# A fused attention and mixture-of-experts layer: six accumulator banks for queries and keys, one value block moved, a square root at the start, 36 short products in front

### What does this kernel compute?

```python
h = rms_norm(x, norm_mix)
qkv = (h @ w_in).reshape(B, S, 3, 16, 64)
q = rms_norm_f32(qkv[:, :, 0], q_gain)
k = rms_norm_f32(qkv[:, :, 1], k_gain)
v = qkv[:, :, 2]
# three dilated causal branches of q, k, v, joined by their softmax weights
x = x + attention(q, k, v) @ w_out
h = rms_norm(x, norm_ffn)
# each token: best of 8 groups, best 2 of its 8 experts
x = x + sum(gate * (silu(h @ w_gate[e]) * (h @ w_up[e])) @ w_down[e])
```

### What does the change do?

Queries and keys rotate through six banks (0, 1, 4, 5, 2, 3) in place of four, and TensorE waits for the unit six places earlier; the first two value units wait for the query and key units that held banks 2 and 3. The second step of the value block and the turning of the last key unit stand ahead of the second scores, where they stood behind them. ScalarE takes the square root of a constant 1 first of all, in a scratch location that is written again later. TensorE begins with 36 products of 128 x 128 two-byte ones into bank 3, whose contents are not used.

```diff
--- before.py
+++ after.py
@@ -123,7 +123,7 @@
         REGION = 4096
         PAR = -(-PARAMS // 8) * 8
         LOGITS_PAST = 160
-        STATISTICS = 6 * TILES + 3 * 16 + 1 + 2 * TILES * HEADS
+        STATISTICS = 6 * TILES + 3 * 16 + 1 + 2 * TILES * HEADS + 1
         SMALL = PAR + 3 * 512 + LOGITS_PAST + STATISTICS
         ring_sb = ctx.enter_context(nc.sbuf_tensor("ring", [P, (RING + 1) * PIECE], F32))
         regions = ctx.enter_context(nc.sbuf_tensor("regions", [P, 4 * REGION], F32))
@@ -276,6 +276,7 @@
         head_rstd = take(16).rearrange("p (b n) -> p b n", b=2)
         token_rstd = head_rstd
         qk_scale = take(1)
+        plain_one = take(1)
         neg_max = take(TILES * HEADS)
         row_sum = take(TILES * HEADS)
         row_inv = row_sum
@@ -300,6 +301,7 @@
         extra_in = sem("extra_in")
         ring_in = [sem(f"ring_in{s}") for s in range(RING)]
         tables_ready = sem("tables_ready")
+        one_set = sem("one_set")
         pool_step = sem("pool_step")
         qk_scale_ready = sem("qk_scale_ready")
         ssq_done = sem("ssq_done")
@@ -380,6 +382,7 @@
         COMBINE_BANK = (7, 5)
         LAG = 3
         MIXES = 4 * TILES
+        WARM = 36
 
         def where(n):
 
@@ -391,7 +394,7 @@
 
         def proj_bank(u):
 
-            return (0, 1, 4, 5)[u % TILES] if u < QK_UNITS else 2 + u % 2
+            return (0, 1, 4, 5, 2, 3)[u % 6] if u < QK_UNITS else 2 + u % 2
 
         def score_bank(n):
 
@@ -547,6 +550,9 @@
         @block.tensor
         def _(pe):
             mm, tr = nc.tensor.matmul, nc.tensor.transpose
+            pe.wait_ge(pool_step, 1)
+            for _ in range(WARM):
+                mm(bank[3][:, 0:P], ones_bf[:, :], ones_bf[:, :], start=True, stop=True)
             pe.wait_ge(params_in, 16)
 
             def split_product(out, hi, lo, w_hi_c, w_lo_c, first, final):
@@ -577,8 +583,10 @@
                 t, half = 2 * (step // 4) + step % 2, step // 2 % 2
                 u = TILES * b + t
                 if half == 0:
-                    if TILES <= u < QK_UNITS:
-                        pe.wait_ge(qk_normed, u - TILES + 1)
+                    if 6 <= u < QK_UNITS:
+                        pe.wait_ge(qk_normed, u - 5)
+                    elif QK_UNITS <= u < QK_UNITS + 2:
+                        pe.wait_ge(qk_normed, QK_UNITS - 4)
                     elif u >= QK_UNITS + 2:
                         pe.wait_ge(v_done, u - QK_UNITS - 1)
                 for c in range(4 * half, 4 * half + 4):
@@ -713,12 +721,15 @@
                     mix(1, TILES - 1, half, range(c, c + 1))
 
             for n in range(UNITS + LAG):
+                if n == 1:
+                    project(QK_UNITS // TILES, 1)
+                    turn_qk(QK_UNITS - 1)
                 if n < UNITS:
                     scores(n)
-                if n < 2 * V_UNITS:
+                if n < 2 * V_UNITS and n != 1:
                     project(QK_UNITS // TILES + n // (2 * TILES), n % (2 * TILES))
-                if n < 2:
-                    turn_qk(QK_UNITS - 2 + n)
+                if n == 0:
+                    turn_qk(QK_UNITS - 2)
                 if n == UNITS - 1:
                     mix(1, 2, 1)
                 if n in (27, 30):
@@ -887,6 +898,8 @@
         @block.scalar
         def _(act):
             fn = nc.scalar.activation
+            act.wait_ge(one_set, 1)
+            fn(std2[:, 0:1], plain_one, ACT.Sqrt)
             act.wait_ge(params_in, 16)
             def split_hi(p):
 
@@ -1383,6 +1396,7 @@
         def _(pool):
             gp = nc.gpsimd
 
+            gp.memset(plain_one, 1.0).then_inc(one_set, 1)
             gp.memset(ones_bf[:, :], 1.0).then_inc(pool_step, 1)
             pool.wait_ge(pool_step, 1)
             pool.wait_ge(router_in, 16)
```

### What did one profiled run look like?

One profiled execution on the slowest core, in us unless ns is written; L12 is line 12 of the kernel. 1 busy time (PEld: TensorE's weight loads), 2 busy tenths in 40 slices (PEclk: granted clock), 3 DMA queues, 4 the chain that ended last, 5 costly groups with the idle time before them and its releaser, 6 DMA issues.

```text
span 1238.9 us, 30033 instructions
## 1 busy us (share of the span) xinstructions
PE 982.2 (79%) x13342; PEld 708.3 (57%) x13342; DVE 372.9 (30%) x870; ACT 261.4 (21%) x630; POOL 93.8 (8%) x94
## 2 busy tenths in 40 slices
PE   7899999998997877677777777777777687768777
PEld 6677777776665555455545455455554455446454
DVE  5675445446322212121212121212122121212123
ACT  7345555445111101110111011011101110111010
POOL 0000353441000000000000000000000000000000
PEclk9999999999999889898889988999899898998999
DMA  8121116507999999999999999999999999999994
GB/s 304 68 103 68 69 35 239 204 1 276 428 426 424 427 427 425 425 427 425 425 424 426 425 427 425 426 427 426 426 425 427 425 425 426 425 426 426 425 388 169
DMA packets 36101, 428.82 MB, mean 346 GB/s; under 512 B 3968, under 2 KB 4096, under 8 KB 11008
## 3 DMA queue, kind: packets, MB, share of 16 engines
q1 hardware_dynamic: 35968, 426.73, 82.2%
HBM read 424.62 MB, written 2.10 MB: 344 GB/s over the span
## 4 chain that ended last, share of the span: by engine, by line
DMA 44%; PE 43%; DVE 4%; issue 4%; ACT 3%; SPq 1%; DVEq 0%
DMA ring<-w_down 41%; PE bank L842 8%; PE bank L863 7%; PE bank L801 6%; PE bank L796 6%; PE bank L554 3%; PE bank L556 3%; PE bank L555 3%; DMA ring<-w_up 2%; PE bank L631 1%; PE bank L644 1%; PE bank L660 1%; DVE slot_lo L1084 1%; DMA regions<-x 1%; PE bank L707 1%
## 5 line engine op out<-in xcount | busy, mean ns | idle before, releaser
L842 PE MATMUL bank<-ring,regions 128*32 128x128 f32 x8192 | 251.0, 277 | 61.0 <-DMA ring<-w_up 59.9
L842 PEld LDWEIGHTS bank<-ring,regions 128*32 128x32 f32 x8192 | 221.4, 111 | 125.7 <-DMA ring<-w_up 71.4
L863 PE MATMUL bank<-ring,regions 128*32 128x256 f32 x2048 | 164.4, 475 | 94.4 <-DMA ring<-w_down 70.1
L863 PEld LDWEIGHTS bank<-ring,regions 128*32 128x32 f32 x2048 | 82.0, 131 | 149.7 <-issue 108.3
L801 PE MATMUL bank<-regions 128*128 128x512 f32 x272 | 138.2, 635 | 27.7 <-issue 27.7
L796 PEld LDWEIGHTS bank<-regions 128*128 128x128 f32 x1024 | 128.8, 204 | 35.5 <-issue 35.5
L1359 DVE COPY regions<-bank 32x256 f32<-32x256 f32 x128 | 54.3, 424 | 295.4 <-PE bank L863 294.5
L796 PE MATMUL bank<-regions 128*128 128x128 f32 x1024 | 141.0, 294 | 0.0
L1057 ACT ACTIVATE regions<-bank 128x128 f32<-128x128 f32 x64 | 17.7, 277 | 534.3 <-PE bank L842 534.3
L1341 DVE TENSOR_TENSOR regions<-regions,bank 128x512 f32<-128x512 f32 x136 | 93.3, 686 | 71.1 <-PE bank L801 69.4
L1355 DVE TENSOR_TENSOR regions<-regions,bank 128x128 f32<-128x128 f32 x64 | 18.4, 288 | 283.5 <-ACT regions L1057 283.5
(11 more groups left out here) (144 smaller groups left out, 790.5 us busy)
## 6 DMA issues: line engine op xcount, KB each, us to landing
ring<-w_gate SPq DMA_DIRECT2D x64, 2048.0 KB, 37.5
ring<-w_up SPq DMA_DIRECT2D x63, 2048.0 KB, 36.7
ring<-w_down SPq DMA_DIRECT2D x62, 2048.0 KB, 35.6
ring<-w_pairs SPq DMA_DIRECT2D x24, 512.0 KB, 4.5
ring<-w_down SPq DMA_DIRECT2D x4, 1024.0 KB, 6.9
ring<-x_turned SPq DMA_DIRECT2D x8, 256.0 KB, 6.8
ring<-w_pairs SPq DMA_DIRECT2D x8, 256.0 KB, 6.9
regions<-x SPq DMA_DIRECT2D x4, 512.0 KB, 10.9
```

The lines of the kernel that those rows point to most:

```text
L842: last = mm(bank[2 + u % 2][SLOTS * j:SLOTS * (j + 1), what * P:(what + 1) * P], xT[:, b, k, SLOTS * e:SLOTS * (e + 1)], ring[:, piece_of( ...
L863: last = mm(bank[6][SLOTS * q:SLOTS * (q + 1), 0:256], hiddenT[:, SLOTS * j:SLOTS * (j + 1)], ring[:, piece_of(n_down, first_turn), j * D ...
```

### How fast was the old version?

| what | before |
|---|---|
| median of 3 runs | 1244.94 us (1243.96 to 1245.11) |
| the profiled execution's own time | 1241.0 us |
| its span in the trace | 1238.9 us |
| TensorE matmul busy | 982.2 us (79%) |
| VectorE busy | 372.9 us (30%) |
| ScalarE busy | 261.4 us (21%) |
| bytes moved, mean rate | 428.82 MB, 346 GB/s |
| TensorE busy from 30 to 40 us, granted clock | 5.85 us, 0.83 |
| ScalarE's table load ahead of the first square root | 1.28 us, from 25.74 us |
| first VectorE normalizations of a unit (line 1132) | 34.52 and 36.68 us, 0.69 us each |
| waits of TensorE for VectorE line 1132 at line 554, and at line 601, to 330 us | 4.2 us (one), 1.6 us (two) |

### What did the forecast say?

TensorE was taken to set the time where the change acts, bandwidth the transfers from 310 us. Gains 1.7 + 5.6 + 1.1 = 8.4 us off 1244.9 gave 1236.5 us, between 1234.6 and 1239.6; faster by over 0.2% 0.92.

### Faster or slower?

The edit saved 0.67% of the run time.

| | before | after |
|---|---|---|
| median | 1245.11 us (1243.96 to 1246.26, 5 runs) | 1236.86 us (1232.03 to 1239.10, 5 runs) |
| ratio, 95% interval | | 0.9933 (0.9913 to 0.9952) |
| profiled execution, its span | 1241.0, 1238.9 us | 1237.22, 1235.1 us |
| TensorE matmul busy | 982.2 us | 985.8 us |

The change gains 8.2 us. The trace after shows where the lead over the trace before arises, and that it doesn't arise quite where the prediction put it. The timeline of TensorE in the kernel after, columns as in the earlier trace rows: the short products, the first real ones, and the first unit turned (line 609, which was line 601).

A forecast was written before the change was run, and what follows sets the result against it.

The forecast's parts named there:

- The wait at the second block: Second block's first 24 products: banks 2 and 3 are free, so the 4.15 us wait and slow start go, gaining 5.6 us.
- the first normalization ends in time for those transposes: Transpose behind the second block's first products, near 35 us: needed normalization, 37.4 before less 1.3 us table load, costs no wait.
- The value block ahead of the second scores: Second scores: a value block fills their 1.82 us mask wait; third scores wait some 0.7 us; gain 1.1 us.
- The 36 short products: Kernel start: from about 1 us they should leave the clock high, saving 1.7 us of slow first products; otherwise 1238.2 us.
- A lead ahead of 300 us becomes the same lead at the end: Expert weight transfers from 310 us, steady at 425 GB/s, should begin and end earlier by what TensorE gains ahead.
- The prediction's way to a slower kernel: Stages to 300 us: denser TensorE work gets less clock, 5% over 260 us costing 13 us, 1249.5 us; slower 0.03.

### Why the time fell as forecast, and where the prediction was wrong

The forecast was 1236.5 us from three gains of 1.7, 5.6 and 1.1 us; the kernel took 1236.86 us, 8.2 us less than before. The main cause is the two extra accumulator banks, which remove a wait of 4.15 us and the slow products behind it. With them alone TensorE reached the third scores 5.5 us earlier than in the kernel before (115.28 us against 120.74 us), and the kernel's ratio was 0.9956 (0.9940 to 0.9973), about 5.5 us by that ratio and 4.1 us by the medians. With four banks and all the rest of the change the ratio was 0.9968 (0.9954 to 0.9982).

- **The wait at the second block, 5.6 us forecast: right.** In the first trace of the old kernel TensorE finished the first block at 31.12 us and reached the transposes behind the next 24 products at 42.27 us, 11.15 us later, through a wait of 4.15 us and slow products behind it. With six banks 24 products take 5.5 us and nothing waits, a gain of 5.7 us. That the first normalization ends in time for those transposes was right too, and it did not need the early table load: with the banks alone it ended at 35.25 us and the transposes came at 36.80 us, without a wait.
- **The value block ahead of the second scores, 1.1 us forecast: right in kind, a little small.** The 1.82 us wait for masks went and one of 0.60 us appeared ahead of the third scores (0.7 forecast). From the transposes ahead of the second scores to the third scores TensorE needed 6.30 us before and 4.89 us after, a gain of 1.4 us.
- **The 36 short products, 1.7 us forecast: wrong.** The prediction said they "should leave the clock high", since the idle stretch behind them is shorter than the 4.15 us after which products had been slow. The step took two things for granted. The first is that the short products raise the clock at all: all 36 started 0.107 us apart, the 1.2 GHz level, and in two of three traces with 36 of them (one of the changed kernel, one of the kernel with four banks) the real products were slow from the first, the clock rising only at 10.4 and 10.1 us. The second is that a raised clock outlasts the gap: in the third trace it had risen as the short ones ended, at 4.8 us, the real ones started at 7.87 us after 2.87 us of idleness, and from 8.2 to 11.5 us they were slow, 0.43 us apart. A wait known to be long enough to lose the clock says nothing about shorter ones: the kernel with four banks had the clock at 1.00 through a wait of 2.54 us and lost it 0.8 us behind it, while the old kernel kept it after the 1.82 us wait at 115 us. Without the short products the ratio was 0.9936, with them 0.9933. With 80, the clock rose at 6.45 us while they still ran, all real products ran at the 0.23 us pitch, and the slow start of 1.6 us was gone; but they ran on 0.9 us past the time at which the first real product could have started, so about 0.7 us was gained. Whether 36 would do in a better place, right up to the first real product, no run tells.
- **A lead ahead of 300 us becomes the same lead at the end: nearly.** The two traces after lead the matching two before by 6.9 and 7.5 us at the third scores (the second by a first product that came 0.85 us earlier, where the first came 0.46 us later), and by 5.0 and 7.0 us at the first gather. The loss of 1.8 and 0.6 us goes with a stretch of low clock between 280 and 290 us, a mean of 0.63 and 0.69 in two 5 us slices of the first trace and 0.66 in one of the second, which neither trace of the old kernel has. What brings it is open. The stage of experts behind it took 938.8 to 942.9 us in eight traces of six kernels, in no order with the edits, at the same 425 GB/s.

The prediction's way to a slower kernel, less clock over 260 us for the denser work, didn't come: in both traces of the changed kernel the granted clock was 1.00 from 20 to 280 us.

So the two gains that were real sum to 7.1 us (5.7 and 1.4), and the total came out near the forecast 8.4 us with one term missing. That the time fits within 0.4 us is luck; that it lies in the stated range is mostly the banks' term. The measured gain is 8.2 us with an interval of about 6 to 11 us, and 12.4 us in a second set of runs (ratio 0.9913, interval 0.9881 to 0.9945); the traces show 3.8 and 7.5 us of span. The difference lies in the old kernel: both its profiled executions took 1241.0 us, at the low end of its times (1240.7 to 1248.3 us), where its medians in these two sets are 1245.1 and 1245.5 us (1243.4 us in a third). Why most of its executions take longer than the profiled ones is open, and no run tells it.

### What carries over to other kernels?

Before a producer waits for a consumer to empty an accumulator, look for banks that a later stage owns and this stage leaves idle: here two of them removed a wait of 4 us and the low clock behind it. When short products are put in front to raise TensorE's clock, look in the trace for two things: whether their own spacing halves before they end (36 here never did it, 80 did at 6.45 us), and whether the real ones are ready before they end (80 held them up 0.9 us). Don't take an idle stretch for harmless because a longer one was harmful. A total that fits doesn't confirm the terms: check each in the new trace.

### What did the runs show of the hardware that was not expected?

**A VectorE operation held up by GpSimd.** In the kernel before, VectorE's split (line 1084) that starts at 30.00 us takes 2.39 us where its neighbours take 0.75 us. It starts while GpSimd multiplies the router table, and ends 0.55 us after that. The timeline of GpSimd and of VectorE, before:

```profile
29.47 2.37 POOL L1389 TENSOR_TENSOR smalls<-smalls 128x1024 f32<-128x1024 f32 x1 [28.52 <-DMA smalls<-params]
```

```profile
30.00 2.39 DVE L1084 SCALAR_TENSOR_TENSOR slot_lo<-ring,smalls,slot_hi 128x512 fp32r<-128x512 f32 x1
```

In the second trace of the old kernel it is the next split, 2.38 us long, that ends 0.55 us after GpSimd. It stood on the path to the first normalization, inside the 4.15 us wait, and the prediction didn't see it. With the table load no longer in front, the four splits have all started before GpSimd does and are through in 2.74 us in place of 4.38 us. A tiny operation behind them is held up instead, until GpSimd ends: 0.41 us in place of 0.23 us in the kernel after, 0.58 us with four banks. VectorE's reduction between them, 0.68 us, is not.

With four banks this explains why the second block started 2.05 us earlier and not 1.3 us. The splits lasted 1.64 us less and the tiny operation 0.35 us more; the table load of 1.28 us was gone, but ScalarE waited 0.53 us for x in that trace. 1.64 - 0.35 + 1.28 - 0.53 is 2.04 us. With six banks nothing waits for this chain, and it costs no time.

By the Trainium skill, "SBUF — State Buffer", section "SBUF: two separate sides", the port pair that VectorE and GpSimd share is the one place on the engines' side where they contend. The rows agree in that a 0.75 us split took 2.39 us and ended only after GpSimd did.

**The early square root.** The old kernel loaded tables at 3.92 us for its first copy and at 25.74 us for its first square root. In the changed one a single load at 0.75 us, for the square root of 1, served the copies and squares too, and both others vanished. In the old kernel the second load took 1.28 us and the square root began at 27.04 us, 1.30 us after the load's start. The Trainium skill, "ScalarE: Activation LUTs", section "What ACT_TABLE_LOAD costs", gives about 1283 ns for the load, which agrees, and about 1380 ns of drain beside it, which this trace doesn't show.

**The clock at the start differs from run to run.** The slow start without short products was 1.4, 1.7, 2.2 and 2.8 us in four traces, of three kernels; the first two are of one kernel, the old one, with 6 and 8 products at the slow pitch. The Trainium skill, "TensorE: Matmul & The Clock Gate", section "What's actually happening", says that the number of slow products at the start of the same kernel varies; the two traces of the old kernel agree.
